# Weight loads cut to one matmul group each, seven PSUM banks in one pool, four convolution buffers, and a ring of 116 weight tiles

### Which function is being tuned?

```python
def short_conv_mixer(h, prev, w_in, w_conv, w_out):
    bg, cg, v = jnp.split(h @ w_in, 3, axis=-1)
    y, new_prev = causal_dwconv3(cg * v, prev, w_conv)
    return (bg * y) @ w_out, new_prev
...
def conv_ffn(h, prev, w_up, w_conv, b_conv, w_down):
    g, a = jnp.split(h @ w_up, 2, axis=-1)
    gc, new_prev = causal_dwconv3(g, prev, w_conv)
    return (jax.nn.silu(gc + b_conv) * a) @ w_down, new_prev
...
    for i in range(DEPTH):
        h = rmsnorm(x, g_mix[i])
        ...                      # mixer i % 3: short_conv, chunk_mlp or pool
        x = x + y
        h = rmsnorm(x, g_ffn[i])
        y, st = conv_ffn(h, ffn_prev[i], f_w_up[i], f_conv[i], f_conv_b[i], f_w_down[i])
        x = x + y
```

### Which lines change?

Every piece of the weight stream becomes what one matmul group uses: 8 tiles (7 or 8 for the parts of the down projection), except the spatial mixer's 32-tile `bv` pieces and the pooling weights. A pass has 355 loads instead of 155, and 24 semaphores serve them. Each part of a down group signals `grp`. The pools E, L and O become one pool of seven banks. There are four `G` and four `T` buffers, and the ring holds 116 tiles. The scheduler's assumed first landings, the landing time of the second pass's inputs and its ranks are other numbers, so the order of work on all engines changes. GpSimd's preparation of the pooling masks is put between the first loads instead of behind them.

```diff
-RING = 132
-NLOADSEM = 16
+RING = 116
+NLOADSEM = 24
 LEAD = 72
 SLAG = 56
-FIRST_LOADS = (18.5, 27.0, 32.0, 38.0)
-
-RANK = {"stat": 0, "rsq": 1.5, "nrm": 2, "y": 5, "res": 0.5, "acc": 4, "lastacc": 0.5, "sq": 1.5, "lastsq": 1, "vcp": 5,
-        "gmul": 1, "aid": 3, "amul": 4.5, "head": 5, "taps": 4, "silu": 1, "umul": 2, "vsq": 2, "vsum": 2, "vrs": 2.5,
-        "vn": 4.5, "sb": 2, "bmul": 1, "lastres": 1, "zhi": 2, "zlo": 1.5, "pool": 4, "phin": 2, "phout": 4, "xin": 0,
+FIRST_LOADS = (16.5, 17.5, 18.5, 25.0, 26.0, 27.0, 30.5, 31.5, 32.5, 36.0, 37.0, 38.0)
+
+RANK = {"stat": 0, "rsq": 2.5, "nrm": 2, "y": 3.5, "res": 0.5, "acc": 3, "lastacc": 1, "sq": 4, "lastsq": 1, "vcp": 1,
+        "gmul": 1.5, "aid": 2, "amul": 2.5, "head": 4.5, "taps": 4, "silu": 4.5, "umul": 3.5, "vsq": 2, "vsum": 2, "vrs": 3,
+        "vn": 0.5, "sb": 2, "bmul": 0, "lastres": 0, "zhi": 0, "zlo": 2, "pool": 4, "phin": 1.5, "phout": 5, "xin": 0,
         "yst": 0, "mm": 3, "ogrp": 3, "bv": 3, "bs": 3, "cg": 3, "pz": 3, "py": 3}
...
-            plan += [("ain", i, jc, 24) for jc in range(KC)]
-            plan += [("out", i, q, 16) for q in range(4)]
+            plan += [("ain", i, x, 8) for x in range(3 * KC)]
+            plan += [("out", i, mo, 8) for mo in range(KC)]
         elif kind == 1:
             plan += [("bv", i, h, 32) for h in range(2)]
-            plan += [("bu", i, q, 16) for q in range(4)]
-            plan += [("out", i, q, 16) for q in range(4)]
+            plan += [("bu", i, dc, 8) for dc in range(KC)]
+            plan += [("out", i, mo, 8) for mo in range(KC)]
         else:
             plan.append(("cg", i, 0, 16))
-        plan += [("up", i, m, 16) for m in range(MC)]
-        plan += [("dn", i, mo, 22) for mo in range(KC)]
+        plan += [("up", i, x, 8) for x in range(2 * MC)]
+        plan += [("dn", i, x, (8, 7, 7)[x % 3]) for x in range(3 * KC)]
     return plan
...
-            j = self.first_load[kind, i, m]
             kept = self.by.get(("hout", ) + (self.before_lane(pi, t)[0], i, kind, m, self.before_lane(pi, t)[1]))
             need, late = (h[:6], h[6:]) if m == 0 else ((), ())
             if kind == "ain":
-                gv = self.pe("mm", key + (0,), 8 * mm, after=need, late=late, takes="E", signals=("grp",), load=(pi, j),
+                gv = self.pe("mm", key + (0,), 8 * mm, after=need, late=late, takes="ps", signals=("grp",), load=(pi, self.first_load["ain", i, 3 * m + 0]),
                              t=t, i=i, m=m, part=0, conv=kind, pi=pi)
-                gc = self.pe("mm", key + (1,), 8 * mm, takes="E", signals=("grp",), load=(pi, j), t=t, i=i, m=m,
+                gc = self.pe("mm", key + (1,), 8 * mm, takes="ps", signals=("grp",), load=(pi, self.first_load["ain", i, 3 * m + 1]), t=t, i=i, m=m,
                              part=1, conv=kind, pi=pi)
-                gb = self.pe("mm", key + (2,), 8 * mm, takes="L", signals=("grp",), load=(pi, j), t=t, i=i, m=m,
+                gb = self.pe("mm", key + (2,), 8 * mm, takes="ps", signals=("grp",), load=(pi, self.first_load["ain", i, 3 * m + 2]), t=t, i=i, m=m,
                              part=2, conv=kind, pi=pi)
-                gb.frees = True
+                gv.frees = gc.frees = gb.frees = True
...
             else:
-                gg = self.pe("mm", key + (0,), 8 * mm, after=need, late=late, takes="E", signals=("grp",), load=(pi, j),
+                gg = self.pe("mm", key + (0,), 8 * mm, after=need, late=late, takes="ps", signals=("grp",), load=(pi, self.first_load["up", i, 2 * m + 0]),
                              t=t, i=i, m=m, part=0, conv=kind, pi=pi)
-                ga = self.pe("mm", key + (1,), 8 * mm, takes="L", signals=("grp",), load=(pi, j), t=t, i=i, m=m,
+                ga = self.pe("mm", key + (1,), 8 * mm, takes="ps", signals=("grp",), load=(pi, self.first_load["up", i, 2 * m + 1]), t=t, i=i, m=m,
                              part=1, conv=kind, pi=pi)
-                ga.frees = True
+                gg.frees = ga.frees = True
                 v = self.add("head", key, "act", self.cost(t, 1.6, 1.0), after=[gg, kept], takes="gt", gives=gg,
                              signals=("hin", "idn", "hout"), t=t, i=i, m=m, pi=pi)
...
-            j = self.first_load[kind, i, mo if kind == "dn" else mo // 2]
-            for lo, hi in cuts:
+            for x, (lo, hi) in enumerate(cuts):
+                j = self.first_load[kind, i, 3 * mo + x if kind == "dn" else mo]
                 need, late = (inner[lo:min(hi, nk - 1)], inner[nk - 1:hi]) if mo == 0 else ((), ())
-                g = self.pe("ogrp", key + (lo,), (hi - lo) * mm, after=need, late=late, takes="O" if lo == 0 else None,
-                            signals=("grp",) if hi == nk else (), load=(pi, j), t=t, i=i, mo=mo, lo=lo, hi=hi, nk=nk,
+                g = self.pe("ogrp", key + (lo,), (hi - lo) * mm, after=need, late=late, takes="ps" if lo == 0 else None,
+                            signals=("grp",), load=(pi, j), t=t, i=i, mo=mo, lo=lo, hi=hi, nk=nk,
                             out=kind, pi=pi, gkey=key)
                 if lo == 0:
                     first = g
                 g.info["first"] = first
-            g.frees = kind == "dn" or mo % 2 == 1
+                g.frees = True
             res.append(self.add("res", key, "dve", self.cost(t, 0.7, 0.3),
...
-        pools = {"E": [0, 1], "L": [2, 3, 4], "O": [5, 6], "st": [7], "gt": [0, 1, 2], "sq": [0, 1], "hf": [0, 1]}
+        pools = {"ps": [0, 1, 2, 3, 4, 5, 6], "st": [7], "gt": [0, 1, 2, 3], "sq": [0, 1], "hf": [0, 1]}
...
-                olds = [b for b in range(max(0, nextload - 24), nextload) if shares_room(nextload, b)]
+                olds = [b for b in range(max(0, nextload - NLOADSEM), nextload) if shares_room(nextload, b)]
...
         WR = sb("WR", (128, RING * 128), BF16)
-        G = [sb(f"G{r}", (128, 514)) for r in range(3)]
-        T = [sb(f"T{r}", (128, 512)) for r in range(3)]
+        G = [sb(f"G{r}", (128, 514)) for r in range(4)]
+        T = [sb(f"T{r}", (128, 512)) for r in range(4)]
         SQ = [sb(f"SQ{r}", (128, 512)) for r in range(2)]
...
-                    if d["conv"] == "ain":
-                        lo, name = (2 - d["part"]) * 128, f"m{d['i']}"
-                    elif d["conv"] == "up":
-                        lo, name = d["part"] * 128, f"f{d['i']}"
-                    else:
-                        lo, name = (d["m"] % 2) * 128, f"m{d['i']}"
+                    name = f"f{d['i']}" if d["conv"] == "up" else f"m{d['i']}"
                     for k in range(KC):
                         chunk_normed(w, d["pi"], name, t, k)
-                        ins = e.matmul(PS[:, d["place"], 0:n], lhsT=wv[:, k, lo:lo + 128], rhs=H[:, k, t0:t0 + n],
+                        ins = e.matmul(PS[:, d["place"], 0:n], lhsT=wv[:, k, :], rhs=H[:, k, t0:t0 + n],
                                        start=k == 0, stop=k == KC - 1)
                     ins.then_inc(S["grp"], 1)
                 elif p.kind == "ogrp":
-                    wv = weights(p, d["nk"])
-                    lo = (d["mo"] % 2) * 128 if d["out"] == "out" else 0
+                    wv = weights(p, d["hi"] - d["lo"])
                     if d["out"] == "dn":
                         kind, conv = "umul", "up"
                     else:
                         kind, conv = ("amul", "ain") if d["i"] % 3 == 0 else ("bmul", "bu")
                     for k in range(d["lo"], d["hi"]):
                         w.wait_ge("mul", O.count("mul", kind, d["pi"], d["i"], conv, k, t))
-                        ins = e.matmul(PS[:, d["first"].info["place"], 0:n], lhsT=wv[:, k, lo:lo + 128],
+                        ins = e.matmul(PS[:, d["first"].info["place"], 0:n], lhsT=wv[:, k - d["lo"], :],
                                        rhs=INNER[t][:, k, :], start=k == 0, stop=k == d["nk"] - 1)
-                    if d["hi"] == d["nk"]:
-                        ins.then_inc(S["grp"], 1)
+                    ins.then_inc(S["grp"], 1)
                 elif p.kind == "stat":
...
-                if j < 5:
-                    w.wait_ge(("xin3_0", "w0", "xin3_1", "xin7_1", "w2")[j], 16)
+                if j < 15:
+                    w.wait_ge(("xin3_0", "w2", "xin3_1", "xin7_1", "w8")[j // 3], 16)
                 if O.load_after[j] is not None:
                     w.wait_ge("grp", of(O.load_after[j], "grp"))
...
-            for j in range(first + 12):
+            bands(0, WIN[0])
+            bands(1, WIN[1])
+            for j in range(3):
                 load(j)
-            bands()
+            bands(2, WIN[2])
+            bands(3, WIN[3])
+            for j in range(3, 6):
+                load(j)
+            first_bands()
+            for j in range(6, first + 12):
+                load(j)
```

More of the change, by code:

```diff
@@ L80, in pack_stream @@
         if kind == "ain":
-            cols = np.concatenate([np.arange(x * 128, x * 128 + 128) + o for o in (0, 1024, 2048)])
-            a = _kp(inp["a_w_in"][j], cols)
```

(49 more changed lines are left out.)

### What did one profiled run look like?

How to read it: one execution, slowest core, us unless ns; L and a number is a source line. 1 busy time by engine, 2 the same in 40 slices (tenths; PEclk the granted TensorE clock), 3 DMA queues, 4 the chain that set the end, 5 groups by cost and what they waited for, 6 DMA issues and landing times.

```text
span 2834.3 us, 45325 instructions; the slowest of 8 cores (2812.0 to 2834.3 us)
## 1 busy us (share of the span) xinstructions
PE 2699.7 (95%) x14954; PEld 1316.8 (46%) x14954; DVE 1668.4 (59%) x2778; ACT 1239.2 (44%) x3157; POOL 176.7 (6%) x355
## 2 busy tenths in 40 slices
PE   5989999999988999999998999999999999999998
PEld 2435544455554545444544444444444544444443
DVE  5666535776468643577635675446653865357653
ACT  3347523376347641346623255323552554225541
POOL 0020000000000000000000000000000000000000
PEclk9999999999999999999999999999999999999999
DMA  6534333443331433334335544344444244433544
GB/s 130 109 67 68 59 62 60 83 68 63 70 63 20 86 63 61 64 58 78 64 61 148 116 76 78 65 80 75 68 73 77 46 83 71 86 65 69 84 83 121
DMA packets 58467, 213.89 MB, mean 75 GB/s; under 512 B 7040, under 2 KB 9216, under 8 KB 57472
## 3 DMA queue, kind: packets, MB, share of 16 engines
q0 software_dynamic: 44640, 185.62, 38.6%
q1 hardware_dynamic: 13600, 25.38, 2.6%
HBM read 384.27 MB, written 12.29 MB: 140 GB/s over the span
## 4 chain that ended last, share of the span: by engine, by line
PE 84%; DMA 8%; DVE 4%; issue 2%; ACT 1%; POOL 0%; SPq 0%; DVEq 0%; POOLq 0%; ACTq 0%
PE PS L766 55%; PE PS L778 25%; DMA WR<-wstream 6%; PE PS L801 2%; DVE H L1060 1%; DMA POOLSC<-xT 1%; DMA X<-xT 1%; DVE X L1096 1%; DVE X L1098 0%; PE PS L830 0%; DMA X<-xsT 0%; DVE T L1024 0%; SPq L1289 0%; PE PS L810 0%; DVE T L1027 0%
## 5 line engine op out<-in xcount | busy, mean ns | idle before, releaser
L766 PE MATMUL PS<-H,WR 128*128 128x512 bf16 (+1 forms) x9280 | 1751.0, 349 | 55.5 <-DMA WR<-wstream 39.7
L766 PEld LDWEIGHTS PS<-H,WR 128*128 128x128 bf16 x9280 | 831.8, 98 | 945.2 <-issue 91.5
L778 PE MATMUL PS<-IN,WR 128*128 128x512 bf16 (+1 forms) x4480 | 849.9, 347 | 26.4 <-DMA WR<-wstream 18.1
L778 PEld LDWEIGHTS PS<-IN,WR 128*128 128x128 bf16 x4480 | 400.3, 98 | 456.0 <-issue 40.8
L1024 DVE SCALAR_TENSOR_TENSOR T<-G,PV,T 128x512 f32<-128x512 f32 (+1 forms) x520 | 347.3, 668 | 306.6 <-ACT T L914 257.4
L1027 DVE SCALAR_TENSOR_TENSOR T<-G,PV,T 128x512 f32<-128x512 f32 (+1 forms) x520 | 349.0, 671 | 55.5 <-DVE T L1024 1.8
L1136 DVE TENSOR_TENSOR IN<-PS,T 128x512 bf16<-128x512 f32 (+1 forms) x440 | 265.3, 607 | 195.6 <-PE PS L766 173.3
L921 ACT ACTIVATE T<-T 128x512 f32<-128x512 f32 (+1 forms) x440 | 251.0, 573 | 252.6 <-DVE T L1027 251.5
L913 ACT COPY G<-PS 128x512 f32<-128x512 f32 (+1 forms) x440 | 230.0, 523 | 279.9 <-PE PS L766 276.2
L1096 DVE TENSOR_TENSOR X<-PS,X 128x512 f32<-128x512 f32 (+1 forms) x264 | 159.2, 604 | 311.5 <-PE PS L778 307.7
L1188 POOL DMA_DIRECT2D WR<-wstream x310 | 163.7, 529 | 2601.9 <-PE PS L766 1697.2
(11 more groups left out here) (110 smaller groups left out, 826.8 us busy)
## 6 DMA issues: line engine op xcount, KB each, us to landing
WR<-wstream POOLq DMA_DIRECT2D x210, 512.0 KB, 5.6
WR<-wstream POOLq DMA_DIRECT2D x64, 704.0 KB, 6.8
WR<-wstream POOLq DMA_DIRECT2D x32, 768.0 KB, 8.1
yT<-X SPq DMA_DIRECT2D x32, 256.0 KB, 2.7
X<-xT SPq DMA_DIRECT2D x16, 256.0 KB, 8.6
WR<-wstream POOLq DMA_DIRECT2D x4, 1024.0 KB, 8.9
IN<-xT SPq DMA_DIRECT2D x14, 256.0 KB, 5.8
STF<-st_f SPq DMA_DIRECT2D x1, 1496.0 KB, 8.3
```

The lines of the kernel that those rows point to most:

```text
L766: ins = e.matmul(PS[:, d["place"], 0:n], lhsT=wv[:, k, lo:lo + 128], rhs=H[:, k, t0:t0 + n], start=k == 0, stop=k == KC - 1)
L778: ins = e.matmul(PS[:, d["first"].info["place"], 0:n], lhsT=wv[:, k, lo:lo + 128], rhs=INNER[t][:, k, :], start=k == 0, stop=k == d["nk"] - 1)
```

### How fast was the old version?

| | |
|---|---|
| median of 3 runs | 2830.19 us (2828.06 to 3340.87) |
| the profiled execution | 2835.88 us, span 2834.3 us on its slowest core |
| spans of the 8 cores | 2812.0 to 2834.3 us |
| granted TensorE clock, mean | 0.987 to 0.990 |
| TensorE busy | 2699.7 us, 95% of the span, 14954 matmuls |
| VectorE, ScalarE, GpSimd busy | 1668.4 us, 1239.2 us, 176.7 us |
| chain of work that ended last | TensorE 84%, DMA 8%, VectorE 4% |

### Faster or slower?

New time over old: 0.9847, so faster.

The changed kernel takes 2786.76 us (2783.12 to 2787.54, 4 runs) against 2829.96 us before: a ratio of 0.9847, 95% interval 0.9828 to 0.9866, about 43 us less.

A forecast was written before the change was run, and what follows sets the result against it. TensorE was taken as the bound, busy for 2699.7 of 2834.3 us. The terms -30 - 8 - 6 + 10 summed to -34 us, giving 2796 us, 8 times in 10 between 2762 and 2834.

The forecast's parts named there:

- Half of the 57.8 us of waits for weights goes, -30 us.: TensorE's matmul waits for weights: smaller pieces land earlier and free room sooner, so about half is saved, -30 us.
- A pool of seven banks saves 8 us of waits for banks.: TensorE's PSUM bank waits for products and residual, 5.8 + 5.7 us: one pool should take most, -8 us.
- The start gains 6 us.: Kernel start: first group waits for 256 KB, not 768 KB, and TensorE idles between pieces at clock 0.91; -6 us.
- The wait of the statistics for the sum of squares: At the start, the statistics' 16.1 us wait for the sum of squares was forecast to stay untouched.
- Smaller packets, more semaphore waits and a shifted order of work cost 10 us.: Weight queue and TensorE: some transfers come later, with more semaphore waits and a shifted order of work; +10 us.
- Short packets that cost as much as long ones would bring 2874 us.: Weight queue near 75%, smaller ring no longer hides transfers, weight waits double: +58 us less 14, about 2874 us.

### Why the total came out right while the terms did not

The kernel went from 2829.96 to 2786.76 us (ratio 0.9847); 2796 us had been forecast, with 2762 to 2834 as the range. The main cause of the gain is two parts that gain together what neither is shown to gain alone. Weight pieces of one matmul group cut TensorE's waits for weights from 57.8 to 14.4 us. New ranks, the numbers by which the kernel's own list scheduler decides which work of an engine goes first, keep the saved time from coming back as waits for VectorE and ScalarE. The combinations measured ("masks early" means that GpSimd prepares the pooling masks before and between the first loads, as in the change):

| | old ranks | new ranks (and landing time of the second pass's inputs) |
|---|---|---|
| large pieces, three PSUM pools | 1 | 1.0036 |
| small pieces (masks early too), three PSUM pools | 0.9935 | 0.9814 |
| large pieces; one pool, four buffers, ring of 116 | not run | 1.0061 |
| small pieces (masks early too); one pool, four buffers, ring of 116 | 0.9908 | 0.9847 |

By the mean span of the eight cores, the new ranks take 26 us off small pieces with three pools (2802.1 to 2776.5) and 24 us with the one pool (2800.1 to 2776.3), and add 10 us to large pieces (2820.2 to 2830.6). Small pieces in place of large ones, with all the rest new and GpSimd's mask preparation behind the first loads in both, take 62 us off (2839.5 to 2777.6).

That the sum came within 9 us of the measured time is in part luck: the pieces alone gave less than was booked for them, and the new order of work, booked as a cost, gave what was missing.

Point by point:

- **"Half of the 57.8 us of waits for weights goes, -30 us."** The mechanism was right, the size wrong in both directions. Three quarters of the waits went (on the slowest core 43 us, in the mean over the cores 34). But small pieces with the old ranks and pools saved 18 us of time for 44 us of waits: TensorE's waits for the other engines rose from 65.5 to 88.9 us. A wait that is ended is not worth its length when others take its place; whether these stood hidden behind it or came with the new order is not shown.
- **"A pool of seven banks saves 8 us of waits for banks."** No run bears this step out. The waits that it named shrank (5.8 to 3.1 us for the products, 5.7 to 0.2 us for the residual), yet small pieces with the new ranks and the three old pools took 0.9814, no longer than the whole change at 0.9847. With the old ranks the ratio went the other way, 0.9935 to 0.9908, and with large pieces and new ranks it rose, 1.0036 to 1.0061; in the mean span the pool, the fourth buffers and the ring of 116 together are worth 2 us and nothing with small pieces, and cost 9 us with large ones. With small pieces the waits for other engines do fall by 4.2 and 5.8 us in the mean over the cores, but those for weights rise by 3.3 and 4.5 us, and the granted clock is lower (0.987 and 0.989 in place of 0.991 and 0.992). That the rise comes from the smaller ring is likely and not shown, since the three were only changed together.
- **"The start gains 6 us."** It gained 2.6 us: TensorE is busy for 34.4 us of the first 60 in place of 31.8. The waits for weights there fell from 10.8 to 3.0 us, and waits of 5.0 us for a square and 2.5 us for normed rows took their place. The wait of the statistics for the sum of squares stayed, 14.3 us in place of 15.1, as had been said. The granted clock gave nothing back: it was 1.00 between 20 and 40 us and then 0.83, where it had been 0.91 in both stretches.
- **"Smaller packets, more semaphore waits and a shifted order of work cost 10 us."** The step that failed most. The shifted order was booked as a cost, and on small pieces it was a gain: the new ranks took the ratio from 0.9935 to 0.9814 with three pools and from 0.9908 to 0.9847 with one, 1.2% and 0.6%, or 26 and 24 us of the mean span. They did not remove the waits for VectorE and ScalarE that the profile before showed (65.5 us, more than the weights); these are 66.1 us after. They kept them from rising to the 82 to 89 us that small pieces had with the old ranks. The ranks decide which of that work goes first, so a change of ranks should have been a term with both signs. The cost of the packets was small: the weight queue's share of the DMA engines rose from 38.6% to 44.0%, though it carries 2.3 times the packets, and GpSimd's 710 issues of 0.53 us lie off the path.
- **"Short packets that cost as much as long ones would bring 2874 us."** They do not: at 75% of the engines that would have shown, and it is 44.0%. A 256 KB piece lands in 3.9 us where one of 512 KB took 5.6. By these two rows an estimate of the part that does not shrink is 3.9 - (5.6 - 3.9) = 2.2 us. The Trainium skill, page "DMA: Bandwidth & Descriptors", section "Anatomy of one DMA — SWDGE (gpsimd) path", states about 2.0 us fixed beside a part that scales with the bytes. These two rows agree, though loosely: with small pieces, new ranks and the old pools a small piece took 4.4 us, and the same estimate gives 3.2. The Trainium skill, same page, section "Bandwidth", advises batches of 1 MiB or more for bandwidth. Here smaller pieces were better all the same, since the weight queue was under half busy and TensorE waited for the landing of a piece.
- **What the forecast did not see.** In the kernel before, GpSimd prepared masks from 178.8 to 196.1 us while three loads stood behind it in the same engine's list, and TensorE waited 8.63 us for them (8.6 to 12.2 us on the eight cores). Moving the masks alone gave 0.9956, about two thirds of what the loads with the moved masks gave (0.9935); these intervals overlap, so that smaller pieces alone shorten the time in the old order is not shown beyond the masks. In the changed kernel, putting the masks back behind the first loads cost nothing that shows (2786.95 us). Whether small pieces cover such a gap, or the mask work only falls in a better stretch there (98.6 to 114.8 us), is not separated.

A small piece is waited for by itself, lands sooner and frees its room earlier. The earlier freeing carries the smaller part: with room freed only by the old large pieces the changed kernel took 0.9868, an interval that overlaps that of 0.9847, and its mean wait for weights was 18.3 us, in place of 11.5 in the change and 45.7 before. The first two were not taken apart.

What stays open: which of the changed ranks does it, or whether the landing time set for the second pass's inputs has a share, since they were changed together; and why the small pieces with the old ranks made the other waits longer. With the scheduler each change of input moves the whole order, and no run moved a single rank. So it is open too whether these ranks suit small pieces as such, or only this one order; each of the two sets did better on the stream that it came with. Large pieces with the new ranks and the masks early were not run; with the masks late TensorE's longest wait there was 12.1 us, again behind the mask work. The pool, the buffers and the ring were not taken apart.

### What carries over to other kernels?

The length of a wait in the profile is not what ending it gives: here ending 44 us of waits for weights gave 18 us, and ending one wait of 8.6 us gave 0.44%, some 12 us, as 10 us of other waits for weights went with it. Before booking a wait, look at what waits just behind it, and sum the waits for all the other releasers as a second number beside it, over all cores and not the slowest alone. When a change hands a list scheduler new priorities, treat them as a part of the change with a price of either sign: here the same ranks cost 0.4% on one weight stream and gave 0.6 to 1.2% on another. And look at what else stands in the list of the engine that issues the loads: here 17 us of setup work between two loads ended in a wait of the busiest engine.

### What did the hardware show that was not expected?

Cutting the mean size of the packets from about 4.2 to 1.8 KB (185.62 MB in 44640, 185.64 MB in 102240) raised the weight queue's busy time on the DMA engines only from 38.6% of 2834.3 us to 44.0% of 2784.5 us, a factor of 1.12. In the other runs with small pieces it was 42.1 to 46.0% of their spans, a factor of 1.07 to 1.18. With 710 loads as with 310 the time of one issue on GpSimd was 527 to 669 ns, and the doubled issues did not slow VectorE: its convolution operation at 128x512 took 751 ns before and after.
